# A first GLU half on scaled rows with a later bias, gates as columns, and LayerNorms moved out of the first down projection

### What is the reference?

```python
c_act = silu(c)
shift1, scale1, gate1, shift2, scale2, gate2 = split(c_act @ w_ada + b_ada, 6)
h = layernorm(x) * (1 + scale1) + shift1
z = h @ w_in + b_in                       # 1024 -> 7168
a_val, a_gate, b_gb, b_gc, b_x, g_a, g_b = split(z)
u   = a_val * sigmoid(a_gate)             # GLU
u   = silu(layernorm(conv31(u) + cb, ln_a_g, ln_a_b))
y_a = u @ w_a_out + b_a_out
v   = b_gb * conv3(b_gc * b_x)
y_b = v @ w_b_out
out = (sigmoid(g_a) * y_a + sigmoid(g_b) * y_b) @ w_o + b_o
x   = layernorm(ALPHA * x + (1 + gate1) * out, ln1_g, ln1_b)
h   = layernorm(x) * (1 + scale2) + shift2
f   = square(relu(h @ w_up + b_up))       # 1024 -> 4096
x   = layernorm(ALPHA * x + (1 + gate2) * (f @ w_down + b_down), ln2_g, ln2_b)
```

### What does the change do?

- The order of the first loads: two `w_ada` tiles (scale), the first two weight tiles in halves, two `w_ada` tiles (shift), the next two weight tiles in halves; x tiles 4 to 6 wait for the first `w_ada` tile, 7 and 8 for the first weight half.
- The first GLU half runs on `hs`, LayerNorm's output times the scale, with LayerNorm of tiles 4 to 8 between; results are kept raw in float32. The shift's part of the projection is 64 matmuls of one column on the same weights and enters as a bias; sigmoid, product and mask (`finish`) follow two at a time behind the pairs of the second half. `hT` itself is modulated later for all other projections.
- The gates are made as columns, transposed to rows, and spread over the partitions through DRAM (`gd`); their weights are loaded later.
- In `down` of the first block two weight tiles instead of three are shared by the tail, three LayerNorms are done in the tail, and five are put between the pairs of the second `up`. `down` of the second block is as before.

```diff
     for b in range(NB):
         for g in range(2):
             for c_ in (1024 + g * 512, g * 512):
-                if b == 0 and g == 0:
+                if b == 0:
                     wtiles.append([(0, 256, wsrc2(w_in, c_)), (256, 512, wsrc2(w_in, c_ + 256))])
                 else:
                     wfull(w_in, 0, c_)
...
             ws_issue(i, (0, 1))
             ws["issued"] += 1
 
-    def ws_first():
+    def ws_first(mid):
         for i in range(NWB):
             ws["slot"][i] = ws["free"].pop(0)
         for i, x_ in ((0, 0), (1, 0), (0, 1), (1, 1)):
             ws_issue(i, (x_,))
-        for i in range(2, NWB):
-            ws_issue(i, (0, 1))
+        mid()
+        for i, x_ in ((2, 0), (3, 0), (2, 1), (3, 1)):
+            ws_issue(i, (x_,))
         ws["issued"] = NWB
 
     def ws_get():
...
@@ -465,20 +464,34 @@
                                                 pvec[:, PV_BADA + dst:PV_BADA + dst + 8], ALU.add, ALU.add),
                reads=[bank_res[bi], r_pvec], writes=[rm])
 
-    arow = [sb(OFF_BC + i * 2048, [1, 512], F32, "arow") for i in range(4)]
-    r_arow = [newres("arow%d" % i, OFF_BC + i * 2048, 2048) for i in range(4)]
-
-    def ada_gate(nt, gb, rgb):
-        half = nt % 2
-        wt, wr = side[nt]
-        i_ = {4: 0, 5: 1, 10: 2, 11: 3}[nt]
+    gcol = [sb(OFF_TQ + 2304 + i * 32, [128, 8], F32, "gcol") for i in range(2)]
+    r_gcol = [newres("gcol%d" % i, OFF_TQ + 2304 + i * 32, 32) for i in range(2)]
+    r_gd = [Res("gd0"), Res("gd1")]
+
+    def ada_gate(i_):
+        nts = ((4, 5), (10, 11))[i_]
         bi = brot.next()
-        g = PEGroup(pe, bank_res[bi])
-        g.mm(bank_ap[bi], ones_f[0:1, 0:128], arow[i_], [r_arow[i_], r_const])
-        for kc in range(KC):
-            g.mm(bank_ap[bi], cactb[:, kc, :], wt[:, kc, :], [r_cactb, wr], last=(kc == KC - 1))
-        dve.op(lambda e: e.tensor_scalar(gb[:, half * 512:(half + 1) * 512], bank_ap[bi], 1.0, 1.0 / ALPHA, ALU.add, ALU.mult),
-               reads=[bank_res[bi]], writes=[rgb])
+        ada_cols(nts, bi)
+        dve.op(lambda e: e.scalar_tensor_tensor(gcol[i_], bank_ap[bi][:, 0:8], 1.0, pvec[:, PV_BGT + 8 * i_:PV_BGT + 8 * i_ + 8], ALU.add, ALU.add),
+               reads=[bank_res[bi], r_pvec], writes=[r_gcol[i_]])
+        dve.op(lambda e: e.tensor_scalar(gcol[i_], gcol[i_], 1.0 / ALPHA, None, ALU.mult), reads=[r_gcol[i_]], writes=[r_gcol[i_]])
+
+    grow = [sb(OFF_BC + i * 512, [8, 128], F32, "grow") for i in range(2)]
+    r_grow = [newres("grow%d" % i, OFF_BC + i * 512, 512) for i in range(2)]
+
+    def ada_rows(i_):
+        bi = brot.next()
+        PEGroup(pe, bank_res[bi]).mm(bank_ap[bi][0:8, 0:128], gcol[i_], identf, [r_gcol[i_], r_identf], last=True)
+        dve.op(lambda e: e.tensor_copy(grow[i_], bank_ap[bi][0:8, 0:128]), reads=[bank_res[bi]], writes=[r_grow[i_]])
+        sp.dma(gd[i_].rearrange("(k p) -> k p", p=128), grow[i_], own("gds%d" % i_), reads=[r_grow[i_]], writes=[r_gd[i_]])
+
+    def ada_spread(i_):
+        gb, rgb = ((g1b, r_g1), (g2b, r_g2))[i_]
+        sp.dma(gb, gd[i_:i_ + 1, :].broadcast_to([128, D]), own("gdl%d" % i_), reads=[r_gd[i_]], writes=[rgb])
+
+    shb = sb(OFF_TQ + 2432, [128, 8], BF16, "shb")
+    bfin = sb(OFF_TQ + 2464, [128, 8], F32, "bfin")
+    r_shb, r_bfin = newres("shb", OFF_TQ + 2432, 32), newres("bfin", OFF_TQ + 2464, 32)
 
 
     def ln_stats_a(src, npart, sl, rsrc, halves=(0, 1), aggr=True):
...
+    P1 = p1_setup(0, x_ring(0, [OFF_TMP + 12288] + [OFF_H[1] + i * 4096 for i in range(4)] + [OFF_UR + i * 4096 for i in range(4)]),
                   [OFF_WT + i * 2048 for i in range(5)], True, 3)
-    identf = sb(OFF_TMP, [128, 128], F32, "identf")
-    r_identf = newres("identf", OFF_TMP, 512)
...
+    for nt in (2, 3):
         ada_load(nt, OFF_CB + nt * 8192, nt)
-    ws_first()
-    for nt in (4, 5):
-        ada_load(nt, OFF_H[1] + (nt % 2) * 8192, "h%d" % (nt % 2))
+    ws_first(lambda: [ada_load(nt, OFF_CB + nt * 8192, nt) for nt in (0, 1)])
     cst_f = sb(OFF_TMP + 1024, [128, 256], F32, "cstf")
     r_cstf = newres("cstf", OFF_TMP + 1024, 1024)
-    for i in range(9):
+    for i in range(4):
         P1["load"](i)
-    for i in range(4):
-        sp.dma(arow[i], rows_d[0:1, i * 512:(i + 1) * 512], own("arow%d" % i), writes=[r_arow[i]])
     sp.dma(cst_f, cst_d[:, 0:256], own("cst"), writes=[r_cstf])
     sp.dma(sel, cst_d[:, 256:512], own("sel"), writes=[r_sel])
+    sp.wait_ev(side[2][1].w)
+    for i in range(4, 7):
+        P1["load"](i)
+    sp.wait_ev(wb_res[0][0].w)
+    for i in range(7, 9):
+        P1["load"](i)
     dve.op(lambda e: e.memset(eps_t, EPS), writes=[r_const])
     dve.op(lambda e: e.memset(eps2_t, EPS / (ALPHA * ALPHA)), writes=[r_const])
-    dve.op(lambda e: e.memset(ones_f, 1.0), writes=[r_const])
     dve.op(lambda e: e.tensor_copy(ident, identf), reads=[r_identf], writes=[r_ident])
     act.op(lambda e: e.activation(cact, pvec[:, PV_C:PV_C + 8], AF.Silu), reads=[r_pvec], writes=[r_cact])
     pool.dma(wtab.rearrange("p a b -> p (a b)"), wtab_d, own("wtab"), writes=[r_wtab])
-    for i in range(11):
-        if i < 9:
-            P1["stats"](i)
-            P1["root"](i)
-        if 1 <= i < 10:
-            P1["norm"](i - 1)
-        if i >= 2:
-            P1["trans"](i - 2)
-    dve.op(lambda e: e.tensor_copy(cactb, cact.unsqueeze(2).broadcast_to([128, 8, 128])), reads=[r_cact], writes=[r_cactb])
+    def ln0_tiles(lo_, hi_):
+        for i in range(lo_, hi_ + 2):
+            if i < hi_:
+                P1["stats"](i)
+                P1["root"](i)
+            if lo_ + 1 <= i <= hi_:
+                P1["norm"](i - 1)
+            if i >= lo_ + 2:
+                P1["trans"](i - 2)
+
+    ln0_tiles(0, 4)
     dve.op(lambda e: e.tensor_copy(cmask, cst_f), reads=[r_cstf], writes=[r_cmask])
     bi_ = brot.next()
-    ada_cols((2, 3, 0, 1), bi_)
+    ada_cols((2, 3), bi_)
     ada_mod(bi_, 0, SC1, True, r_mod1)
-    ada_mod(bi_, 8, SH1, False, r_mod1)
+
+    hs = sb(OFF_P, [128, KC, TW], BF16, "hs")
+    _g = new_group(fw, ["hs%d%s" % (c, x_) for c in range(3) for x_ in "ab"], OFF_P, OFF_P + HSZ)
+    r_hs = [(_g[2 * c], _g[2 * c + 1]) for c in range(3)]
+
+    def scale(c):
+        hT, rh = P1["hT"], P1["r_hT"]
+        r0_, r1_ = CH[c]
+        for kc in range(KC):
+            x_ = 0 if kc < 5 else 1
+            src_, dst_ = hT[:, kc, r0_ * PW:r1_ * PW], hs[:, kc, r0_ * PW:r1_ * PW]
+            rd = [rh[1 + t][x_] for t in range(r0_, r1_)] + [rh[0][x_], r_mod1]
+            if kc < 5:
+                dve.op(lambda e: e.tensor_scalar(dst_, src_, modT[:, SC1 + kc:SC1 + kc + 1], None, ALU.mult), reads=rd, writes=[r_hs[c][x_]])
+            else:
+                act.op(lambda e: e.activation(dst_, src_, AF.Identity, scale=modT[:, SC1 + kc:SC1 + kc + 1]), reads=rd, writes=[r_hs[c][x_]])
 
     def modulate(c):
         hT, rh = P1["hT"], P1["r_hT"]
...
 
-    modulate(0)
+
+    RAW = [OFF_CB + 16384 + i * 3200 for i in range(5)] + [OFF_H[1] + i * 3200 for i in range(5)] + [OFF_TMP + 6144, OFF_TMP + 9344]
+    raw = {}
+
+    def half(j, c, wg, rg, wv, rv):
+        c0, n = CH[c][0] * PW, (CH[c][1] - CH[c][0]) * PW
+        off = RAW[len(raw)]
+        t_ = [sb(off + i * 1600, [128, 400], F32, "raw") for i in range(2)]
+        r_ = [newres("raw%d_%d" % (len(raw), i), off + i * 1600, 1600) for i in range(2)]
+        for i, (w_, rw) in enumerate(((wg, rg), (wv, rv))):
+            bi = brot.next()
+            grp = PEGroup(pe, bank_res[bi])
+            for kc in range(KC):
+                grp.mm(bank_ap[bi][:, 0:n], w_[:, kc, j * 128:(j + 1) * 128], hs[:, kc, c0:c0 + n], [rw[j // 2]] + list(r_hs[c]), last=(kc == KC - 1))
+            if i == 0:
+                act.op(lambda e: e.activation(t_[i][:, 0:n], bank_ap[bi][:, 0:n], AF.Identity), reads=[bank_res[bi]], writes=[r_[i]])
+            else:
+                dve.op(lambda e: e.tensor_copy(t_[i][:, 0:n], bank_ap[bi][:, 0:n]), reads=[bank_res[bi]], writes=[r_[i]])
+        raw[(j, c)] = (t_, r_)
+
+    def first_glu():
+        wg, rg, ig = ws_get()
+        wv, rv, iv = ws_get()
+        scale(0)
+        w4 = (wg, rg, wv, rv)
+        def ln0_part(lo_, hi_):
+            for i in range(lo_, hi_ + 1):
+                if i < hi_:
+                    P1["stats"](i)
+                    P1["root"](i)
+                if i > lo_:
+                    P1["norm"](i - 1)
+
+        ln0_part(4, 7)
+        half(0, 0, *w4)
+        P1["trans"](4)
+        half(1, 0, *w4)
+        P1["trans"](5)
+        half(2, 0, *w4)
+        P1["trans"](6)
+        scale(1)
+        half(3, 0, *w4)
+        ln0_part(7, 9)
+        half(0, 1, *w4)
+        P1["trans"](7)
+        half(1, 1, *w4)
+        P1["trans"](8)
+        scale(2)
+        half(2, 1, *w4)
+        half(3, 1, *w4)
+        half(0, 2, *w4)
+        half(1, 2, *w4)
+        bi = brot.next()
+        ada_cols((0, 1), bi)
+        ada_mod(bi, 0, SH1, False, r_mod1)
```

(171 more changed lines are left out.)

### What does the profiler show before the change?

The page is one execution under the profiler, slowest core; times in us unless marked ns, Lnnn a source line. Parts: engine busy times, 40 slices in busy tenths (PEclk is TensorE's granted clock), DMA queues, the critical chain, the costliest instruction groups (busy, mean ns, idle before and its releaser), DMA issues.

```text
span 1180.0 us, 18927 instructions; the slowest of 8 cores (1176.6 to 1180.0 us)
## 1 busy us (share of the span) xinstructions
PE 1105.5 (94%) x6449; PEld 577.7 (49%) x6520; DVE 669.6 (57%) x1131; ACT 427.1 (36%) x752; POOL 162.3 (14%) x141
## 2 busy tenths in 40 slices
PE   1399999999999999999999999999999989999994
PEld 1265776444445677644444444444444434444441
DVE  6343776846653277587787767776055832210567
ACT  2231345834442234584455734546000033320000
POOL 4000011012100000111321021210150000003300
PEclk9999999999999999999999999999999999999997
DMA  9999866998656753497774685638855499655512
GB/s 217 154 172 157 131 91 93 190 187 156 72 73 92 109 89 40 62 175 153 126 135 89 130 157 116 108 72 179 178 79 100 92 219 167 81 83 76 72 54 89
DMA packets 151925, 142.06 MB, mean 120 GB/s; under 512 B 37876, under 2 KB 140660, under 8 KB 151576
## 3 DMA queue, kind: packets, MB, share of 16 engines
q0 software_dynamic: 104144, 86.65, 53.9%
q1 hardware_dynamic: 47688, 54.21, 16.7%
HBM read 202.17 MB, written 16.78 MB: 186 GB/s over the span
## 4 chain that ended last, share of the span: by engine, by line
PE 76%; DVE 11%; issue 5%; DMA 5%; ACT 2%; DVEq 0%; POOL 0%; ACTq 0%; SPq 0%; POOLq 0%
PE bank L161 75%; DMA wada<-w_ada 4%; DVE slot L487 2%; DVE x1r L502 2%; DVE x1r L1134 1%; DVE gt L1132 1%; ACT nb L941 1%; DMA y<-x1r 1%; DVE fT L1114 1%; PE bank L518 1%; DVE cbuf L933 1%; DVE x L504 1%; DVE x L502 1%; DVE x L651 0%; ACT slot L492 0%
## 5 line engine op out<-in xcount | busy, mean ns | idle before, releaser
L161 PE MATMUL bank<-hT,wb 128*128 128x512 bf16 (+4 forms) x2304 | 416.2, 334 | 5.2 <-DVE hT L747 3.3
L161 PEld LDWEIGHTS bank<-hT,wb 128*128 128x128 bf16 x2304 | 221.3, 98 | 169.3 <-issue 15.9
L161 PE MATMUL bank<-h2T,wb 128*128 128x512 bf16 x1002 | 224.8, 381 | 7.8 <-ACT rr L1112 3.9
L161 PE MATMUL bank<-wb,fT 128*128 128x512 bf16 x1004 | 220.3, 379 | 2.1 <-ACT rr L1112 1.0
L161 PEld LDWEIGHTS bank<-h2T,wb 128*128 128x128 bf16 x1024 | 100.0, 98 | 127.8 <-issue 10.7
L161 PEld LDWEIGHTS bank<-wb,fT 128*128 128x128 bf16 x1024 | 100.2, 98 | 122.1 <-issue 1.7
L1114 DVE TENSOR_TENSOR fT<-rr 128x512 bf16<-128x512 bf16 x128 | 64.3, 517 | 99.2 <-ACT rr L1112 98.7
L1112 ACT ACTIVATE rr<-bank,pvec 128x512 bf16<-128x512 f32 x128 | 84.1, 683 | 97.2 <-PE bank L161 86.9
L492 ACT ACTIVATE slot<-slot,eps 128x1 f32<-128x1 f32 (+1 forms) x65 | 17.8, 291 | 275.4 <-DVE slot L489 256.7
L806 ACT ACTIVATE sg<-bank,pvec 128x396 f32<-128x396 f32 (+3 forms) x96 | 52.0, 541 | 101.3 <-PE bank L161 89.4
L1132 DVE TENSOR_TENSOR gt<-bank,g2b 128x512 f32<-128x512 f32 x32 | 21.8, 680 | 107.5 <-PE bank L161 107.5
(11 more groups left out here) (103 smaller groups left out, 1031.7 us busy)
## 6 DMA issues: line engine op xcount, KB each, us to landing
wb<-w_in POOLq DMA_DIRECT2D x18, 1024.0 KB, 16.3
wb<-w_up POOLq DMA_DIRECT2D x16, 1024.0 KB, 14.7
wb<-w_down POOLq DMA_DIRECT2D x16, 1024.0 KB, 10.9
wada<-w_ada POOLq DMA_DIRECT2D x12, 1024.0 KB, 22.5
wb<-w_in POOLq DMA_DIRECT2D x20, 512.0 KB, 12.7
xt<-xs SPq DMA_DIRECT2D x16, 512.0 KB, 12.9
x<-xs SPq DMA_DIRECT2D x16, 512.0 KB, 6.1
x1d<-x SPq DMA_DIRECT2D x16, 512.0 KB, 3.7
```

Source lines behind the costliest of these rows:

```text
L161: inst = pe.h.matmul(out, lhsT, rhs, start=self.first, stop=last)
```

### How long did it take before?

| | before |
|---|---|
| time, median of 3 | 1180.43 us (1179.76 to 1181.08) |
| profiled execution, its own time | 1181.02 us |
| its span, slowest core | 1180.0 us |
| TensorE busy | 1105.5 us (94%) |
| VectorE busy | 669.6 us (57%) |
| ScalarE busy | 427.1 us (36%) |
| TensorE busy in 0 to 20, 20 to 40, 40 to 60 us | 1.63, 8.52, 7.40 us |
| TensorE busy in 850 to 1000 us | 144.59 us |

### What was predicted before the run?

Transfers were taken to bound the kernel at the start. Savings of 9 (start) + 8 (gates) + 4 (down) = 21 us on TensorE's path, less a microsecond or two for late gate loads, gave 1160.5 us, range 1152 to 1169.

### What happened to the run time?

Change in run time: -0.73%.

| | before | after |
|---|---|---|
| time, median of the runs | 1180.1 us (4 runs) | 1171.74 us (4 runs, 1170.93 to 1172.0) |
| ratio | | 0.9927, 95% interval 0.991 to 0.9944 |
| spans of the eight cores | 1176.6 to 1180.0 us | 1164.0 to 1170.6 us |
| TensorE busy | 1105.5 us | 1100.7 us |

The change makes the kernel 8.4 us faster; 1160.5 us was forecast, with a range that ended at 1169. The experiments ran on two other chips, where the kernel before takes 1183.0 us (the first four) and 1182.7 us (the last two). In some runs the cores of one die have a lower granted clock and take longer; the times given here leave such runs out.

The account below looks back on a forecast made before the run.

Parts of the forecast that it names:

- start: Start of the kernel through the first GLU half: first projection at about 40 us, 14 to 15 earlier, 9 us kept.
- gates: Both gates made as columns: 4.1 us of TensorE saved each, 8 for both, if the later load is in time.
- down: End of first down into second up: split LayerNorm removed, five LayerNorms spread over that up, 4 us saved.
- a microsecond or two: Allowance for late gate loads, taken off the 21 us sum of the three savings.
- worst case: Late gate tiles cost twice 8.6 us more, within the slower case of 1194 us; chance of slower 0.05.

### Why was the prediction wrong?

The direction held and the size failed: 20 us were forecast, 8.4 us came. On core 4, the slowest core after, the forecast's three terms came out so: start 2.7 us instead of 9; gates 6.0 us saved ahead of the convolution and 8.3 us lost behind it, 2.3 us lost in all instead of 8 saved; down 8.3 us instead of 4. The main cause of the small gain is a weight load for the first gate that was issued too late: with it issued earlier, the kernel took 0.9882 of the time before instead of 0.9927.

By time, with the new down alone the kernel took 0.9947 of the time before (0.993 to 0.9965), 6 us less; with start, GLU and gates changed too, about 0.9936 on the same chip. With start, GLU and gates changed and the old down it took 0.9965 (0.9953 to 0.9977), 4 us less. So the new down gave from half to most of the gain, and of the 17 us forecast for start and gates only 1 to 4 us reached the end.

**The gates: 8 us forecast, "if its later load is in time"; it was not.** This is the step that cost most. The prediction allowed "a microsecond or two" for late tiles. On the slowest core TensorE waited 5.5 us, the granted clock fell from 1.00 to 0.50, and the stretch from the first convolution matmul to the merge grew from 126.2 to 134.5 us, although a cheaper second gate lies in it. That gave back 8.3 of the 8.7 us by which this core had come earlier. The prediction priced a late tile only in its worst case; the step that failed was to count the later load as in time but for a microsecond or two, without asking what stands before it on GpSimd's queue. Before these loads stood relays of `u` (small transfers that feed the convolution) that waited for VectorE, which had the first half's deferred sigmoid products to do, and the loads came out behind them, at 109.9 us. The change itself had put these relays there: before, SyncE issued them all. With the same loads put two pairs earlier in the program (a pair is one gate and one value projection of the GLU) they came out 3 to 5 us earlier, the wait fell to 0 to 1.1 us, and the kernel took 0.9882 of the time before. So the late issue cost about 0.45%, 5 us (by ratios from two chips). Much earlier was not possible: the tiles go into buffers of the first half's raw results, and VectorE read the last of those until 103.6 us (core 4). Leaving the relays on SyncE was not tried. The "TensorE: Matmul & The Clock Gate" page of the Trainium skill (section "HAM oscillation — how this bites in real kernels") describes such a pair, a wait for a transfer and then work at the cold clock. The trace agrees: the wait ends at 129.1 us, and the granted clock is 0.50 from 128 to 132 us and 0.60 from 132 to 136.

**The gates' saving itself was put too high.** Without the wait, the stretch that holds both gates as columns takes 126.5 us, and it took 126.2 with one gate as rows. So only the 6.0 us of the gate that left the GLU are seen as saved, not 8. The forecast priced a gate as columns at its 64 matmuls (1.9 us); the trace also has the transposes back to rows (0.8 us for both gates) and 1.3 us in which TensorE waits for VectorE's column before them.

**The start: 9 us kept of 14 was forecast; 2.7 to 5 us were kept.** The first projection came even earlier than forecast, at 35.3 instead of 40 us (54.4 before on this core). But the first GLU half took 45.3 us on the slowest core. In it TensorE waited 2.5 us for weights, 2.4 us for VectorE (a scaling 0.5, LayerNorm 1.9) and 1.9 us in the bias matmuls without a named releaser, and its first sixteen matmuls took 2.80 us per eight instead of 1.50. Over the eight cores the first convolution matmul comes 10.9 us earlier by the medians (123.2 to 112.35); less the gate's 6.0 that is 4.9, on the slowest core 2.7. The mechanism was right: waits for transfers and for VectorE, and the added work, took back part of it. The size was too kind.

**Down: 4 us forecast, 6 to 8 measured.** The forecast had one cause: a LayerNorm half that waited 8.5 us for the store of its tile's other half held up the second up, and TensorE stood 3.9 us. That is only part. Behind the 3.9 us wait (core 0) the granted clock was 0.75 and 0.82 for 8 us, and the second up's weights come late too. With only that split of the LayerNorm taken out, the kernel did not get faster (1184.0 and 1187.1 us against 1183.0): the wait for the store was gone, and TensorE waited 0.3 to 7.1 us for those weights. With the whole new down there was no wait there at all; it shares two weight tiles in the tail instead of three, and GpSimd's longest wait for a free weight slot fell from 40.6 to 27.0 us (core 0). From first to last down matmul it takes 331.3 us in the changed kernel, 339.5 before (core 4). That at least the forecast 4 us came is in part luck: the change also removed a wait that the forecast did not have. How much each part gives was not measured.

**A second limit stands behind the first.** When the first gate was moved six pairs later, its wait shrank to 0 to 0.6 us and the merge could start 8 us earlier (core 4), but there TensorE waited 4.7 to 9.2 us for the relays of the convolution's normalized output, and the time stayed at 1176.6 us, in one run, where the kernel before takes 1183.0. That move also brought other adaLN loads closer to these relays (5.8 instead of 12.9 us before the first), so it may have made part of this limit itself; what places the relays later in one kernel than in another was not isolated. With the gate's loads put earlier instead, the relays' wait was 0 to 3.0 us, and in the kernel before it was 0.2 us on one core and none on the others. The best that was measured is 0.9882, about 14 us. In that kernel's profiled execution, on a chip where the kernel before takes 1183.0 us, the three cores with neither wait spanned 1159.2 to 1163.0 us, and the slowest, with 1.1 us for the gate and 3.0 for the relays, 1169.6: where no wait came, nearly the whole forecast gain is there, but the time is that of the slowest core.

### What carries over to other kernels?

The load that was moved into a steady stage was issued when its queue got to it: look at what stands before a load on its queue and whom that waits for. Price a wait of TensorE with the clock behind it (5.5 us of waiting cost 8.3 us here), and before counting a gain, look for the next chain without slack. Spreading a LayerNorm tail over the next stage and releasing weight slots earlier paid here together; taking out the store's wait alone did not.

### What did the runs show of the hardware that was not expected?

- A wait of 5.5 us, until 129.1 us, left TensorE's granted clock at 0.50 from 128 to 132 us and 0.60 from 132 to 136; one of 3.9 us, 0.75 and 0.82 in the next two stretches of 4 us. But the length of the wait alone does not tell the loss: with the loads put earlier, a wait of 0.34 us between one-column matmuls was followed by 0.62 and 0.53 from 126 to 130 us (core 5), while on core 4, where the same matmuls had no wait between them, 16 matmuls behind them took 2.84 us instead of 4.52.
- The first two groups of the first projection (35.3 and 39.1 us) took 2.80 us for eight matmuls, where others of the shape took 1.50; the granted clock reads 1.00 in that stretch. Which of the two is right is open.
- A pair of `w_ada` tiles took 19 us from issue to use in the steady stage; at the start of the kernel before, two such tiles came 8.6 us apart.
